# Depthwise convolution as two half-height products on TensorE, with four changes of order elsewhere

### Which function is being tuned?

```python
def conv_module(u, gate, conv_w, conv_b, norm_g, norm_b):
    h = u * jax.nn.sigmoid(gate)
    pad = CONV_WIDTH // 2                      # CONV_WIDTH = 31
    h = lax.conv_general_dilated(h, conv_w[:, None, :], window_strides=(1,), padding=((pad, pad),),
                                 dimension_numbers=('NWC', 'WIO', 'NWC'),
                                 feature_group_count=h.shape[-1]) + conv_b   # depthwise, 512 channels
    return jax.nn.silu(layer_norm(h, norm_g, norm_b))

def conv_pool_mixer(x, w_in, conv_w, conv_b, norm_g, norm_b, pool_w, pool_scale, w_out):
    proj = x @ w_in
    u, gate, hp = proj[..., :D_CONV], proj[..., D_CONV:2 * D_CONV], proj[..., 2 * D_CONV:]
    a = conv_module(u, gate, conv_w, conv_b, norm_g, norm_b)
    b = pool_module(hp, pool_w, pool_scale)    # windows of 2, 4, 8, 16 tokens
    return jnp.concatenate([a, b], -1) @ w_out
...
def ffn_sub(x, shift, scale, gate, g, b, w1, w3, w2):
    h = modulate(x, shift, scale)
    return layer_norm(ALPHA * x + 0.5 * gate * swiglu(h, w1, w3, w2), g, b)
```

### Which lines change?

A diagonal matrix of 64 channels now fills 64 rows and 128 columns. The columns 0 to 63 hold the tap of the even output token, and the columns 64 to 127 that of the odd one. The input buffer CB keeps even and odd tokens apart, so that one product of 64 rows with 256 columns serves 512 output tokens of 64 channels. A group takes 32 steps of two products, one for each half of the channels (rows 0 to 63, rows 64 to 127), into two banks. ScalarE empties a group with four instructions. GpSimd builds all diagonals of a group with one instruction.

The four changes of order: the layer norm of the last block is spread differently over the first products of the next sub-layer (new plans, ScalarE one unit behind VectorE); the pooling buffers are cleared at their edges only, and earlier; the second weight tile of the first SwiGLU is not requested before the fifth product of the conditioning map; and the first three output projections of the attention stand between its last steps.

```diff
-    NINE = [(), (0,), (1,), (2,), (3,), (4,), (5,), (6,), (7,)]
-    TEN = [None, (), (0,), (1,), (2,), (3,), (4,), (5,), (6,), (7,)]
+    LATER = [None, (), (0,), (1,), (2,), (3,), (4,), (5,), (6,), (7,)]
+    LATER_ACT = [None, (), None, (0,), (1,), (2,), (3,), (4,), (5,), (6,), (7,)]
+    GATED = [None, None, (0,), (1,), (2,), (3,), (4, 5), (6,), (7,)]
+    GATED_ACT = [None, (), None, (0,), (1,), (2,), (3,), (4, 5), (6,), (7,)]
+    LATENT = [None, (0,), (1,), (2,), (3,), (4,), (5,), (6,), (7,)]
+    LATENT_ACT = [(), None, (0,), (1,), (2,), (3,), (4,), (5,), (6,), (7,)]
...
             for j in range(NSLOT):
+                if j == 1:
+                    e.wait_ge(*self.filled.at(('ada', 4)))
...
         for i in range(4):
-            for k in range(31):
-                o = e.tensor_scalar_mul(out=self.DG[:, i, k * 128:(k + 1) * 128], in0=self.IDB, scalar1=self.vcol(CO_CW + i * 31 + k))
-            o.then_inc(*self.dg_done.up(i))
+            taps = self.VEC[:, CO_CW + 64 * i:CO_CW + 64 * (i + 1)]
+            e.tensor_tensor(out=self.DG[:, i, :].rearrange("p (k c) -> p k c", c=64), in0=self.IDB.unsqueeze(1).to_broadcast([128, 64, 64]),
+                            in1=taps.unsqueeze(2).to_broadcast([128, 64, 64]), op=ALU.mult).then_inc(*self.dg_done.up(i))
...
     def pe_conv(self, e, i, tb):
-        b, was = self.banks.take(('cv', i, tb), self.conv_out, ('conv', i, tb))
-        e.wait_ge(*was)
+        b = [0, 0]
+        for half in range(2):
+            b[half], was = self.banks.take(('cv', i, tb, half), self.conv_out, (i, tb, half, 1))
+            e.wait_ge(*was)
         if tb == 0:
             e.wait_ge(*self.cb_halo.at((i, 1)))
             e.wait_ge(*self.dg_done.at(i))
-        for k in range(31):
-            o = e.matmul(self.ps[b], lhsT=self.DG[:, i, k * 128:(k + 1) * 128], rhs=self.CB[:, i, 2 * tb:2 * tb + 2, k:k + 256], start=k == 0, stop=k == 30)
+        for k in range(32):
+            m = (k + 1) // 2
+            for half in range(2):
+                rows = slice(64 * half, 64 * half + 64)
+                o = e.matmul(self.ps[b[half]][:, 0:256], lhsT=self.DG[rows, i, k * 128:(k + 1) * 128],
+                             rhs=self.CB[rows, i, 2 * tb:2 * tb + 2, (k + 1) % 2, m:m + 128], start=k == 0, stop=k == 31)
         o.then_inc(*self.filled.up(('cv', i, tb)))
...
     def act_conv(self, e, i, tb):
         e.wait_ge(*self.filled.at(('cv', i, tb)))
-        e.activation(out=self.CO[tb % 2][:, i, :], in_=self.ps[self.bank[('cv', i, tb)]], func=AF.Identity,
-                     bias=self.vcol(CO_CB + i)).then_inc(*self.conv_out.up(('conv', i, tb)))
+        for half in range(2):
+            out = self.CO[tb % 2][64 * half:64 * half + 64, i, :].rearrange("p (s m r) -> p s m r", s=2, r=2)
+            src = self.ps[self.bank[('cv', i, tb, half)]][:, 0:256].rearrange("p (s m) -> p s m", s=2)
+            bias = self.vcol(CO_CB + 2 * i + half)
+            for r in range(2):
+                rows = slice(64 * r, 64 * r + 64)
+                e.activation(out=out[:, :, :, r], in_=src[rows], func=AF.Identity, bias=bias[rows]).then_inc(*self.conv_out.up((i, tb, half, r)))
         self.act_ln_stat(e, 'conv', tb, i)
...
     def act_mixer(self, e):
         for n, (i, tb) in enumerate(self.UG):
             self.act_gate(e, i, tb)
-            self.act_ln_part(e, 0, 2, n, self.EIGHT)
+            self.act_ln_part(e, 0, 2, n, self.GATED_ACT)
         e.wait_ge(*self.pa_zero.at(0))
-        for gi, tb in self.HP:
+        for n, (gi, tb) in enumerate(self.HP):
             self.act_hp(e, gi, tb)
+            self.act_ln_part(e, 0, 2, 8 + n, self.GATED_ACT)
...
     def dve_cglu(self, e, i, tb):
-        e.tensor_tensor(out=self.CB[:, i, 2 * tb:2 * tb + 2, 15:271], in0=self.ps[self.bank[('u', i, tb)]].rearrange("p (s u) -> p s u", s=2),
-                        in1=self.TA[self.ta[('g', i, tb)]].rearrange("p (s u) -> p s u", s=2), op=ALU.mult).then_inc(*self.cglu.up((i, tb)))
+        e.tensor_tensor(out=self.CB[:, i, 2 * tb:2 * tb + 2, :, 8:136], in0=self.ps[self.bank[('u', i, tb)]].rearrange("p (s m q) -> p s q m", s=2, q=2),
+                        in1=self.TA[self.ta[('g', i, tb)]].rearrange("p (s m q) -> p s q m", s=2, q=2), op=ALU.mult).then_inc(*self.cglu.up((i, tb)))
...
     def dve_mixer(self, e):
+        for i in range(2):
+            e.memset(self.PA[i][:, :, 0:8], 0.0)
+            o = e.memset(self.PA[i][:, :, 264:271], 0.0)
+        o.then_inc(*self.pa_zero.up(0))
         for n, (i, tb) in enumerate(self.UG):
             self.dve_cglu(e, i, tb)
-            self.dve_ln_part(e, 0, 2, n, self.EIGHT)
-
-        e.wait_ge(*self.ln_out.at((0, 2, 7)))
-        for i in range(2):
-            o = e.memset(self.PA[i], 0.0)
-        o.then_inc(*self.pa_zero.up(0))
+            self.dve_ln_part(e, 0, 2, n, self.GATED)
+        self.dve_ln_part(e, 0, 2, 8, self.GATED)
...
         self.dve_fused(e, 2)
+        e.wait_ge(*self.ln_out.at((0, 2, 7)))
         for gi in range(4):
             self.dve_pooling(e, gi)
...
     def pe_attend(self, e):
             if g < 72:
                 for kind, x, nh in self.ahead(h, i)[1:]:
                     self.pe_ahead(e, kind, x, nh, 7)
+            else:
+                if g == 72:
+                    self.banks.next = 0
+                    e.wait_ge(*self.exp_done.at(70))
+                self.pe_attn_out(e, g - 72, 0)
```

More of the change, by code:

```diff
@@ L33 @@
 CO_CW = CO_LNB + 48
-CO_CB = CO_CW + 124
-CO_CNG = CO_CB + 4
+CO_CB = CO_CW + 256
+CO_CNG = CO_CB + 8
 CO_CNB = CO_CNG + 4
@@ L145, in dout @@
             self.dr[name] = nc.dram_tensor(name, list(shape), F32, kind="ExternalOutput").ap()
-        din('xT', [D, T]); din('vecs', [128, NV]); din('ident', [128, 128])
+        din('xT', [D, T]); din('vecs', [128, NV]); din('ident', [128, 64])
         din('cache_ckvT', [256, 512]); din('cache_krT', [64, 512])
@@ L170, in __init__ @@
         self.ADAT = self.alloc((2, 72, 2), F32)
-        self.IDB = self.alloc((128,), BF16)
+        self.IDB = self.alloc((64,), BF16)
         self.ONES = self.alloc((128,), BF16)
@@ L202, in __init__ @@
         self.TN = [[self.view(go + o + 16384 + 2048 * i, (TB,), F32) for i in range(3)] for o in (0, 2 * 22528)]
[L204 to L208, removed]
+        self.DG = self.view(go, (4, 32 * 128), BF16)
+        self.CB = self.big[:, (go + 32768) // 2:(go + 46592) // 2].rearrange("p (i s q m) -> p i s q m", i=4, s=6, q=2)
+        self.PA = [self.view(go + 46592 + 6504 * i, (6, 271), F32) for i in range(2)]
+        self.PB = self.view(go + 59600, (6, 271), F32)
+        self.CO = [self.view(o, (4, TB), F32) for o in (wo + 4 * 4096, go + 46592)]
         self.DT = self.view(wo, (4, T), BF16)
@@ L446, in act_ln_stat @@
             e.wait_ge(*was)
-        e.wait_ge(*(self.conv_out if sub == 'conv' else self.resid).at((sub, c, tb)))
+        e.wait_ge(*(self.conv_out.at((c, tb, 1, 1)) if sub == 'conv' else self.resid.at((sub, c, tb))))
         e.activation(out=self.XB[2 * i][:, 0:w], in_=src, func=AF.Copy).then_inc(*self.ln_cast.up((sub, tb, c)))
@@ L576, in dve_ln_part @@
         elif n < len(plan):
-            for c in plan[n]:
+            for c in plan[n] or ():
                 self.dve_ln_norm(e, sub, tb, c)
@@ L582, in act_ln_part @@
             self.act_ln_std(e, sub, tb)
-        elif n and n < len(plan):
-            for c in plan[n]:
+        elif n < len(plan):
+            for c in plan[n] or ():
                 self.act_ln_out(e, sub, tb, c)
@@ L707, in act_ffn @@
             if f:
-                self.act_ln_part(e, sub - 1, 2, n, self.TEN)
+                self.act_ln_part(e, sub - 1, 2, n, self.LATER_ACT)
             elif n in (JB0 - 2, 2 * JB0 - 2):
@@ L727, in dve_ffn @@
             if f:
-                self.dve_ln_part(e, sub - 1, 2, n, self.TEN)
+                self.dve_ln_part(e, sub - 1, 2, n, self.LATER)
             elif n in (JB0 - 2, 2 * JB0 - 2):
@@ L983, in dve_mixer @@
         e.wait_ge(*self.acc_sq.at((0, 2, KC - 2)))
-        e.memset(self.CB[:, :, :, 0:15], 0.0)
-        e.memset(self.CB[:, :, :, 271:286], 0.0).then_inc(*self.cb_zero.up(0))
+        edges = self.CB.rearrange("p i s q m -> p (i s q) m")
+        e.memset(edges[:, :, 0:8], 0.0)
+        e.memset(edges[:, :, 136:144], 0.0).then_inc(*self.cb_zero.up(0))
+        for i in range(2):
+            e.memset(self.PA[i][:, :, 0:8], 0.0)
+            o = e.memset(self.PA[i][:, :, 264:271], 0.0)
+        o.then_inc(*self.pa_zero.up(0))
         for n, (i, tb) in enumerate(self.UG):
             self.dve_cglu(e, i, tb)
-            self.dve_ln_part(e, 0, 2, n, self.EIGHT)
-        e.wait_ge(*self.ln_out.at((0, 2, 7)))
-        for i in range(2):
-            o = e.memset(self.PA[i], 0.0)
-        o.then_inc(*self.pa_zero.up(0))
+            self.dve_ln_part(e, 0, 2, n, self.GATED)
+        self.dve_ln_part(e, 0, 2, 8, self.GATED)
         for i, tb in self.UG_LAST:
@@ L998, in dve_mixer @@
             e.wait_ge(*self.cglu.at((i, 2)))
```

(45 more changed lines are left out.)

### Where does the old version spend its time?

The page is one execution under the profiler, slowest core; times in us unless marked ns, Lnnn a source line. Parts: engine busy times, 40 slices in busy tenths (PEclk is TensorE's granted clock), DMA queues, the critical chain, the costliest instruction groups (busy, mean ns, idle before and its releaser), DMA issues.

```text
span 2091.0 us, 30437 instructions; the slowest of 8 cores (2079.5 to 2091.0 us)
## 1 busy us (share of the span) xinstructions
PE 1934.8 (93%) x10606; PEld 930.5 (44%) x10799; DVE 858.8 (41%) x1323; ACT 790.2 (38%) x1185; POOL 420.2 (20%) x506
## 2 busy tenths in 40 slices
PE   2999999979899999999999999988999789999997
PEld 1444444434344444444444444434555433444446
DVE  1222225636345322236521123665777574221157
ACT  1223113442667211115521113475777485111135
POOL 1110025695000100035200004500000000000244
PEclk9999999999999999999999999998999999999999
DMA  9976643820204655632442330236777750422202
GB/s 181 190 122 112 113 84 67 143 40 1 51 9 72 102 92 90 109 75 35 78 71 41 56 56 1 48 66 122 130 134 132 132 92 12 85 49 47 42 36 87
DMA packets 162546, 167.41 MB, mean 80 GB/s; under 512 B 126360, under 2 KB 128988, under 8 KB 162144
## 3 DMA queue, kind: packets, MB, share of 16 engines
q0 software_dynamic: 31280, 119.24, 33.6%
q1 hardware_dynamic: 131120, 46.23, 10.6%
HBM read 245.79 MB, written 8.26 MB: 121 GB/s over the span
## 4 chain that ended last, share of the span: by engine, by line
PE 73%; ACT 9%; issue 6%; DMA 6%; DVE 5%; SPq 1%; POOL 0%; DVEq 0%; ACTq 0%; POOLq 0%
PE ps L666 37%; PE ps L680 21%; PE ps L816 4%; DMA big<-w 2%; ACT big L1394 2%; ACT big L559 2%; DMA big<-w_ada 1%; PE ps L795 1%; DVE big L539 1%; PE ps L829 1%; PE ps L367 1%; DVE big L542 1%; DMA big<-big 1%; PE ps L1367 1%; DMA big<-xT 1%
## 5 line engine op out<-in xcount | busy, mean ns | idle before, releaser
L666 PE MATMUL ps<-big 128*128 128x512 bf16 x4132 | 914.4, 380 | 22.5 <-ACT big L706 12.8
L666 PEld LDWEIGHTS ps<-big 128*128 128x128 bf16 x4224 | 411.2, 98 | 516.9 <-issue 32.4
L725 DVE TENSOR_TENSOR big<-ps,big 128x512 bf16<-128x512 f32 x264 | 182.3, 692 | 706.4 <-PE ps L666 625.2
L680 PE MATMUL ps<-big 128*128 128x512 bf16 (+1 forms) x2243 | 456.8, 362 | 2.4
L706 ACT ACTIVATE big<-ps 128x512 f32<-128x512 f32 x264 | 156.9, 595 | 646.1 <-PE ps L666 646.1
L680 PEld LDWEIGHTS ps<-big 128*128 128x128 bf16 x2288 | 223.0, 98 | 230.5
L650 POOL DMA_DIRECT2D big<-w x88 | 47.5, 548 | 845.0 <-PE ps L666 314.2
L597 DVE SCALAR_TENSOR_TENSOR big<-ps,big 128x512 f32<-128x512 f32 (+1 forms) x152 | 109.7, 722 | 260.0 <-PE ps L680 209.8
L542 DVE TENSOR_TENSOR big<-big 128x512 f32<-128x512 f32 (+1 forms) x164 | 150.0, 915 | 30.0 <-ACT big L526 12.8
L557 ACT ACTIVATE big<-big 128x512 bf16<-128x512 f32 x120 | 97.5, 812 | 134.3 <-DVE big L542 134.3
L480 POOL TENSOR_TENSOR big<-big 128x512 f32<-128x512 f32 (+1 forms) x78 | 103.3, 1324 | 179.3 <-DVE big L597 178.7
(11 more groups left out here) (135 smaller groups left out, 1390.8 us busy)
## 6 DMA issues: line engine op xcount, KB each, us to landing
big<-w POOLq DMA_DIRECT2D x88, 512.0 KB, 7.2
big<-w_ada POOLq DMA_DIRECT2D x72, 512.0 KB, 8.5
big<-w POOLq DMA_DIRECT2D x32, 704.0 KB, 7.1
big<-xT SPq DMA_DIRECT2D x6, 1024.0 KB, 16.7
yT<-big SPq DMA_DIRECT2D x16, 256.0 KB, 2.0
big<-cp_w_in POOLq DMA_DIRECT2D x6, 512.0 KB, 13.3
big<-cp_w_out POOLq DMA_DIRECT2D x4, 512.0 KB, 17.3
big<-w_o POOLq DMA_DIRECT2D x4, 512.0 KB, 10.6
```

The lines of the kernel that those rows point to most:

```text
L666: o = e.matmul(self.ps[b[m]], lhsT=self.WJ[j % NSLOT][:, m, k, :], rhs=self.H[:, k, sl], start=k == 0, stop=k == KC - 1)
L680: o = e.matmul(self.ps[b][:, 0:w], lhsT=self.WC[c][:, j, :], rhs=self.G[:, min(tb, 2), j, t0:t0 + w], start=j == 0, stop=j == NJ - 1)
L725: e.tensor_tensor(out=self.G[:, tb, j, :], in0=self.ps[self.bank[('up', f, j, tb, 1)]], in1=self.TA[self.ta[('up', f, j, tb)]], op=ALU.mul ...
```

### How long did it take before?

| what | value |
|---|---|
| median of 3 runs | 2087.54 us (2085.19 to 2090.07) |
| profiled execution, its own time | 2092.6 us |
| span of its slowest core (core 4) | 2091.0 us |
| spans of all cores | 2079.5 to 2091.0 us |
| mean granted TensorE clock of a core | 0.986 to 0.991 |
| TensorE products busy | 1934.8 us (93%) |
| VectorE, ScalarE, GpSimd busy | 858.8, 790.2, 420.2 us |
| chain that ended last, TensorE's share | 73% |
| building of diagonals on GpSimd (L770) | 89.1 us, from 411.6 us on |

### What happened to the run time?

The kernel now needs 1.3% less time.

The kernel after the change takes 2060.1 us (median; before, measured beside it, 2086.4 us). The ratio is 0.987, with a 95% interval of 0.985 to 0.989, so 26 us are gained. Executions in which one die ran at a lower clock are left out of every comparison here.

The account below looks back on a forecast made before the run. The prediction took TensorE to bound the kernel where the change acts. Its gains, 22 (convolution) + 8 (input projections) + 4 (attention end) + 6 (up projections) + 2 (start) = 42 us from 2087.5, gave about 2045 us, range 2022 to 2068.

Parts of the forecast that it names:

- The convolution (22 us forecast): Convolution: paired half-row products cut a group to 4.2 us, freeing 32 us of TensorE, of which 22 us reach the end.
- the forecast's way to the other side: Convolution: halves do not overlap, 14.2 us a group, 88 us more against 20 us won, about 2155 us; slower: chance 0.05.
- The input projections (8 us forecast): Input projections: shorter waits for ScalarE, which waited for clearing of the pooling buffers (5.7 us in one piece), give 8 us.
- The up projections (6 us forecast): Up projections: waits for ScalarE's SiLU total 12.8 us; a later normalization start recovers perhaps 6 us.
- The end of the attention (4 us forecast): End of the attention: TensorE busy 15.2 of 24 us; three output groups moved into it give 4 us.
- The start (2 us forecast): Start of the kernel: limited by transfers, whose order alone changes; 2 us.

### Why the time came inside the forecast range, and which steps were wrong

**The main cause.** The kernel became 26 us faster (2086.4 to 2060.1 us) because the convolution's products on the two row halves run side by side and because the new orders remove waits of TensorE. The same change gave 22 to 26 us back, because the new way of building the diagonals on GpSimd blocks VectorE. When the same diagonals were built by 64 short instructions, each waiting for the one before, the kernel took 2037.7 us, 0.9746 of the kernel before instead of 0.987.

**The forecast** was 2045 us, a gain of 42 us, with a range of 2022 to 2068 us. The measured gain is 26 us. The sum of its five terms was too high by 16 us; no term stood for the cost of building the diagonals.

**The convolution (22 us forecast) was right.** Convolution, pooled products and output projections together fell from 161.8 to 138.1 us, 23.7 us. The forecast took 4.2 us for a group if its two halves run side by side. A group of 31 products took 6.9 us before (222 ns each) and now takes 3.7 us with 64 products (58 ns each). With both products of each step put on the same rows, which leaves half of the channels out, a group took 7.2 us (113 ns each) and the kernel 2092.3 us. The Trainium skill (TensorE: Matmul & The Clock Gate, Part 3) says that small matmuls at different tile positions of the array run concurrently; these traces agree, with 3.7 us against 7.2 us. The same run shows that the forecast's way to the other side was priced too high: without the overlap a group costs 7.2 us and not 14.2 us, and the kernel 2092 us and not 2155 us, because a product of 256 columns costs about half of an old one. The forecast that some of the gain would be lost behind the convolution held too: TensorE's busy time in it fell by 38 us (82.5 to 44.2; the forecast had 32), of which 24 us reached the end. Behind it ScalarE stayed nearly full, 9.8 of the 10.0 us of the pooled products and 44.9 of the 51.4 us of the last output projections.

**The input projections (8 us forecast) were wrong: they became 7.5 us longer on the slowest core.** The prediction read a wait of 5.7 us for ScalarE and expected it and shorter ones to go. They went, and were worth more than forecast: with the four changes of order alone on the old convolution, the stage took 63.0 us instead of 79.4 us. In the changed kernel a new wait took their place. GpSimd ran four instructions of 7 us, and VectorE's products of two SBUF tensors were held meanwhile: one that takes 0.69 us took 22.0 us, and TensorE waited 19.3 us for what came behind it. VectorE's products with one input in PSUM kept their 0.69 us beside the same GpSimd instructions. The forecast said nothing of the building of the diagonals, and so nothing of whom it would block.

The Trainium skill (SBUF — State Buffer, "SBUF: two separate sides") says that a VectorE instruction with two SBUF inputs and a GpSimd instruction that reads SBUF share an access to it, and that the one that starts second blocks for the whole instruction of the other. The traces agree for single instructions (2.9 to 7.4 us beside instructions of 7 us), but they show more than that: three cores after the change, and four of eight with 64 short instructions, were held until the last instruction of an unbroken stream had ended, for up to 32.1 us. With a wait between the GpSimd instructions no core was. With that wait between the four long instructions the kernel took 2051.2 us, 9 to 13 us less than without it, and with 64 short instructions and the wait 2037.7 us, another 13 us less. With 64 short instructions and no wait it took 2073.4 us.

**The up projections (6 us forecast) were mis-sized: 15.9 us.** Three of them became 4.6, 5.7 and 5.6 us shorter, and with the changes of order alone they took the same times. The prediction took half of the 12.8 us that the page puts down to waiting for ScalarE. The same line of the page has 22.5 us of TensorE's idle time before these products; after the change it is 2.7 us.

**The end of the attention (4 us forecast) brought 1.6 us** from the first scores to the end of the output projection, and even that is less than the spread of this stage between cores (310.0 to 315.5 us before, 308.1 to 313.7 us after). TensorE was busier in the last 24 us of the attention (17.2 instead of 15.2 us, clock 0.98 instead of 0.86), but the rest of the output projection then took 65.1 instead of 62.3 us. No run tried this order by itself.

**The start (2 us forecast) came out 1.8 us shorter** on the slowest cores, which is also less than its spread between cores (404.1 to 409.4 us before), so a gain there is not shown. **The latents were not in the sum.** They became 2.8 us longer: under the new plan TensorE waits 5.4 us in one piece for VectorE there.

**The diagonals** were hidden before: 124 instructions took GpSimd 89 us beside the input projections and the first groups of the convolution. With the orders changed and the old convolution kept, the kernel gained only 13 us, because the convolution then waited 13.9 us for them. So the gains of the parts do not add up. The faster building of the diagonals is needed for the new orders to pay, and the way in which it was made faster took 22 to 26 us back.

So the time came inside the range partly by luck: the blocking that nobody counted and the steps that were too high were met in part by up projections worth 10 us more than forecast.

### What carries over to other kernels?

Before many short instructions of a side engine are merged into a few long ones, look at what runs beside them: on GpSimd, list the VectorE instructions in that stretch that read two SBUF tensors, and keep the GpSimd instructions short and apart, by a wait of each for the one before it. Short instructions without that wait were slower here than long ones (2073.4 against 2060.1 us). When cores that run the same program fall into two classes, compare the timelines of one core of each class; the page of the slowest core alone doesn't show that there are two. When an engine's work is called hidden, ask whether it stays hidden once the stage in front of it gets shorter.

### What did the runs show of the hardware that was not expected?

- An unbroken stream of GpSimd instructions with two SBUF inputs of 64 held one VectorE instruction across some 56 of them (32.1 us beside instructions of 0.57 us), on some cores and in the same execution not on others (0.8 us). Every held core had begun the stream without waiting for anything just before it, and every other core had just waited for ScalarE. On the held cores the VectorE instruction also came later in the stream (5.0 us or more after its start, against at most 4.7 us). What decides it inside the chip stays open: no run changed only that start. With one input per GpSimd instruction, a stream that also began without a wait held VectorE only to the end of the running instruction (at most 9.3 us). The kernel before ran an unbroken stream of 124 short instructions with one input (0.72 us each), and the same VectorE product took 0.69 to 0.91 us on its eight cores. Short instructions with one input were not tried in the changed kernel.
- With one input an instruction of 4096 columns took longer on GpSimd (10.6 us) than with two (7.1 us).
- On the held core the products of TensorE after 19.3 us of waiting took 432 ns instead of 216 ns, at a granted clock of 0.52; the mean granted clock of that stage was 0.86, against 0.96 on a core that was held less and 1.00 where nothing was held.
